# Experts' rounds of 32 tokens in four column tiles of TensorE, and the last merge weights requested by ScalarE

**Profiler page.** How to read it: one execution, slowest core, us unless ns; L and a number is a source line. 1 busy time by engine, 2 the same in 40 slices (tenths; PEclk the granted TensorE clock), 3 DMA queues, 4 the chain that set the end, 5 groups by cost and what they waited for, 6 DMA issues and landing times.

```text
span 2656.6 us, 38824 instructions
## 1 busy us (share of the span) xinstructions
PE 2461.8 (93%) x16446; PEld 1573.7 (59%) x16446; DVE 780.5 (29%) x1323; ACT 390.8 (15%) x861; POOL 87.9 (3%) x112
## 2 busy tenths in 40 slices
PE   6999988988999989888999798999999999999997
PEld 5999756666767878777888684333333333333332
DVE  5565631175254444000300002222222222222223
ACT  2100111321221200111100012111111111111111
POOL 0000000000000111000111000000000000000000
PEclk9999988899988999989899898999999999999998
DMA  5555422233323446222555734999999999999992
GB/s 153 145 170 173 132 79 64 64 102 107 96 66 105 140 116 182 67 81 65 146 160 186 274 127 178 403 405 403 398 399 404 403 402 403 404 403 400 398 404 115
DMA packets 339063, 592.74 MB, mean 223 GB/s; under 512 B 16944, under 2 KB 302000, under 8 KB 304864
## 3 DMA queue, kind: packets, MB, share of 16 engines
q1 hardware_dynamic: 316048, 566.16, 57.6%
q10 hardware_dynamic: 21616, 21.29, 2.4%
q0 software_dynamic: 1280, 3.54, 0.6%
HBM read 587.10 MB, written 3.87 MB: 222 GB/s over the span
## 4 chain that ended last, share of the span: by engine, by line
PE 87%; DVE 5%; DVEq 2%; DMA 2%; issue 2%; ACT 1%; ACTq 0%; POOL 0%; SPq 0%; POOLq 0%
PE bank L1683 29%; PE bank L1375 17%; PE bank L1708 9%; PE bank L1400 8%; PE bank L1354 5%; PE bank L1334 4%; PE bank L929 4%; PE bank L1342 1%; DMA arena<-in_w_out 1%; PE bank L819 1%; DVE arena L1577 1%; DVEq L1578 1%; DVEq L609 1%; DVE arena L558 1%; DVE arena L564 1%
## 5 line engine op out<-in xcount | busy, mean ns | idle before, releaser
L1683 PE MATMUL bank<-arena 128*128 128x256 f32 (+3 forms) x3712 | 864.2, 395 | 0.0
L1683 PEld LDWEIGHTS bank<-arena 128*128 128x128 f32 (+2 forms) x3712 | 713.1, 194 | 146.3 <-issue 27.7
L1375 PE MATMUL bank<-arena 128*64 128x512 f32 x2048 | 453.6, 595 | 0.0
L1375 PEld LDWEIGHTS bank<-arena 128*64 128x64 f32 x2048 | 141.4, 137 | 304.3 <-issue 304.3
L1577 DVE TENSOR_TENSOR arena<-arena,bank 128x512 f32<-128x512 f32 x264 | 169.7, 684 | 394.7 <-PE bank L1354 394.7
L1804 ACT ACTIVATE arena<-bank 128x256 f32<-128x256 f32 (+5 forms) x211 | 81.8, 388 | 1004.9 <-PE bank L1683 777.2
L1400 PE MATMUL bank<-arena 128*64 128x512 f32 x1024 | 226.8, 595 | 0.0
L1708 PE MATMUL bank<-tokens_upper,weights_upper 128*128 128x272 f32 (+3 forms) x624 | 181.8, 291 | 5.5 <-DVEq L1912 5.1
L1354 PE MATMUL bank<-arena 64*128 64x512 f32 x528 | 151.4, 651 | 32.3 <-DVEq L1578 31.5
L1708 PE MATMUL bank<-tokens_lower,weights_upper 128*128 128x272 f32 (+3 forms) x624 | 181.4, 291 | 0.0
L1708 PE MATMUL bank<-tokens_upper,weights_lower 128*128 128x272 f32 (+3 forms) x624 | 181.1, 290 | 0.0
(11 more groups left out here) (343 smaller groups left out, 1598.6 us busy)
## 6 DMA issues: line engine op xcount, KB each, us to landing
arena<-in_e_gate SPq DMA_DIRECT2D x64, 2048.0 KB, 7.7
arena<-in_e_up SPq DMA_DIRECT2D x64, 2048.0 KB, 12.2
arena<-in_e_down SPq DMA_DIRECT2D x64, 2048.0 KB, 11.7
arena<-in_w_in SPq DMA_DIRECT2D x116, 1024.0 KB, 5.2
arena<-in_w_branch SPq DMA_DIRECT2D x24, 1024.0 KB, 5.2
arena<-in_w_out ACTq DMA_DIRECT2D x16, 1024.0 KB, 7.6
arena<-in_w_q_up SPq DMA_DIRECT2D x8, 576.0 KB, 3.9
arena<-in_w_kv_up SPq DMA_DIRECT2D x4, 1024.0 KB, 4.9
```

Of the source, the lines that this page charges most:

```text
L1375: mm = pe.matmul(psum[2][64 * n:64 * n + 64, :], XGT[:, b, k, 64 * h:64 * h + 64], w[:, :, k, 256 * n:256 * n + 256], start=h == 0 and k = ...
L1683: mm = pe.matmul(psum[m % 2][0:rows, 0:cols], lhs, rhs, start=first, stop=last)
```

**Starting point.**

| what | value |
|---|---|
| median of three runs | 2657.76 us |
| the profiled execution, its own time | 2658.47 us |
| span of its profile | 2656.6 us |
| PE busy | 2461.8 us, 93% |
| DVE, ACT, POOL busy | 29%, 15%, 3% |
| moved over the DMA queues | 592.74 MB, mean 223 GB/s |
| chain that ended last | PE 87%, DVE 5%, DMA 2% |
| gate/up passes (L1375), in that chain | 17% |
| down passes (L1400), in that chain | 8% |
| expert loads: gate, up and down | 64 requests each of 2048 KB |

**Reference program.**

```python
def hybrid_mixer(h, w_in, gdn_p, mla_p, rwkv_p, w_branch, w_out, cos, sin):
    proj = h @ w_in
    ...
    y_a = gated_deltanet(...)
    y_b = mla(...)
    y_c = rwkv7_time_mix(...)
    gate = jax.nn.sigmoid(gate_logits.astype(F32)).reshape(B, T, N_BRANCH, D_MODEL)
    merged = (gate[:, :, 0] * (y_a @ w_branch[0])
              + gate[:, :, 1] * (y_b @ w_branch[1])
              + gate[:, :, 2] * (y_c @ w_branch[2]))
    return merged @ w_out

def hierarchical_moe(h, ...):
    g_top, g_idx = lax.top_k(xt @ w_rg + b_rg, 1)            # one of 4 groups
    e_top, e_idx = lax.top_k(e_in_group, TOP_K)              # two of its 8 experts
    gate_w = jax.nn.softmax(e_top, axis=-1) * p_group
    ...
    def expert_block(args):
        xb, e = args
        return (jax.nn.silu(xb @ w_gate[e]) * (xb @ w_up[e])) @ w_down[e]
    ...
    # x = x + mixer; x = x + moe(rmsnorm(x)); out = rmsnorm(x)[:, 16:]
```

**Patch.** CAP goes from 64 to 32. Gather, gate/up and down each use four column tiles of 32 tokens in place of two of 64; a tile of gate/up covers 128 columns of each matrix in place of 256, and gathered rows, hidden rows and results take half of their former width in SBUF. The results are spread back from four row tiles, and the four parts of a combine go in two pairs. The layout of gate and up in a slot gives each partition two runs of four rows in place of one run of eight. In the merges, SyncE stops at the 51st of the 72 merge loads and goes on to the experts; ScalarE requests the other 21 between its own evacuations. The count that lets the third expert slot be filled moves from the end of the merges to the block behind the 32nd, and from there on the gated blocks pass through a part of Y that is free by then.

```diff
--- before.py
+++ after.py
@@ -32,7 +32,7 @@
 EPS = 1e-6
 RLN_EPS = 64e-5
 NE, NG, EPG = 32, 4, 8
-CAP = 64
+CAP = 32
 IN0_BA = 4096
 IN0_CQ = IN0_BA + 16
 IN0_CKV = IN0_CQ + QL
@@ -708,6 +708,7 @@
         r_up, r_st, r_yo, r_yp = sem("rwkv_increments"), sem("rwkv_state"), sem("rwkv_chunk_kept"), sem("rwkv_chunk_out")
         r_yn, r_yt, r_v1, r_v2, r_y = sem("y_normed"), sem("y_turned"), sem("y_variance"), sem("y_root"), sem("rwkv_output")
         mg_done = sem("merged")
+        N_LATE = N_MERGE + 51
         xh, h2s = sem("residual_loaded"), sem("residual_added")
 
 
@@ -737,6 +738,8 @@
                 wb = w_branch[b].rearrange("(k p) n -> p k n", p=128)
                 for pair in range(4):
                     n = N_MERGE + 24 * turn + 12 * s + 3 * pair
+                    if n >= N_LATE:
+                        return
                     at = BR * s + 256 * pair
                     gate = IN0_GATE + D * b + at
                     load_w(n, win[:, :, gate:gate + 128], 16, 128)
@@ -888,10 +891,12 @@
                 merge_block(pe, u)
             pe.wait_ge(r_y, 1)
             pe.sem_inc(e_used, 2)
-            for u in range(32, 48):
+            merge_block(pe, 32)
+            pe.wait_ge(mg_done, 32)
+            pe.sem_inc(e_used, 1)
+            for u in range(33, 48):
                 merge_block(pe, u)
             pe.wait_ge(mg_done, 48)
-            pe.sem_inc(e_used, 1)
 
             def turn_sum(p):
 
@@ -959,10 +964,39 @@
 
         def merge_evac(act, u):
             m = M_MERGE + 2 * u
+            gb, bb = merge_pair(u)
             if u >= 2:
                 act.wait_ge(mg_done, u - 1)
-            evac(act, m, GB[:, u % 2, :], ACT.Sigmoid, cols=SEQ)
-            evac(act, m + 1, BB[:, u % 2, :], cols=SEQ)
+            evac(act, m, gb, ACT.Sigmoid, cols=SEQ)
+            q, odd = divmod(u, 2)
+            if odd:
+                late_load(act, 3 * (q + 2), m + 1)
+            else:
+                late_load(act, 3 * (q + 1) + 1, m + 1)
+            evac(act, m + 1, bb, cols=SEQ)
+            if odd:
+                late_load(act, 3 * (q + 1) + 2, m + 2)
+
+        def merge_pair(u):
+
+            if u < 32:
+                return GB[:, u % 2, :], BB[:, u % 2, :]
+            return Y[:, 0, u % 2, :], Y[:, 0, 2 + u % 2, :]
+
+        def late_load(act, at, products):
+
+            n = N_MERGE + at
+            if n < N_LATE or n >= N_OUT:
+                return
+            assert uses_with(n - 4) == products
+            pair, what = divmod(at - 48, 3)
+            col = 256 * pair + 128 * (what // 2)
+            if what == 1:
+                src = w_branch[BRANCHES[2]].rearrange("(k p) n -> p k n", p=128)[:, :, col:col + 256]
+            else:
+                gate = IN0_GATE + D * BRANCHES[2] + col
+                src = w_in.rearrange("(k p) n -> p k n", p=128)[:, :, gate:gate + 128]
+            act.dma_start(ring[:, n % 4, :].rearrange("p (k n) -> p k n", k=src.shape[1]), src).then_inc(wld[n % 4], 16)
 
         def out_load(act, p):
 
@@ -1207,12 +1241,13 @@
                                            rwkv_u.rearrange("(h c) (s t) -> h s c t", h=4, s=C)[h]).then_inc(q_ul, 16)
                     pool.wait_ge(pev, M_MERGE + 2 * u + 2)
                     dst = MG[:, j, :]
+                    gb, bb = merge_pair(u)
                     if turn == 0:
-                        pool.tensor_tensor(dst, GB[:, u % 2, :], BB[:, u % 2, :], ALU.mult).then_inc(mg_done, 1)
+                        pool.tensor_tensor(dst, gb, bb, ALU.mult).then_inc(mg_done, 1)
                     else:
-                        pool.tensor_tensor(BB[:, u % 2, :], GB[:, u % 2, :], BB[:, u % 2, :], ALU.mult)
+                        pool.tensor_tensor(bb, gb, bb, ALU.mult)
                         pool.drain()
-                        pool.tensor_tensor(dst, dst, BB[:, u % 2, :], ALU.add).then_inc(mg_done, 1)
+                        pool.tensor_tensor(dst, dst, bb, ALU.add).then_inc(mg_done, 1)
             pool.wait_ge(f_ld, 80)
             for p in range(8):
                 pool.wait_ge(h2s, 2 * p + 2)
@@ -1247,12 +1282,13 @@
         assert A_RS + 1192 + 64 <= A_RING + 8192
 
         SELT = view(A_RING + 8192 + 8192, 2, 2 * 128)
-        XG = view(A_RING + 5888, 1024)
-        YS = view(A_RING + 4864, 1024)
-        XGT = view(A_RING, 2, 8, 128)
-        SL = view(A_RING + 2048, 256)
-        AA = view(A_RING + 2304, 256)
-        ATT = view(A_RING + 2560, 2, 128)
+        XG = view(A_RING + 5888, 512)
+        YS = view(A_RING + 4864, 512)
+        XGT = view(A_RING, 2, 4, 128)
+        SL = view(A_RING + 2048, 128)
+        AA = view(A_RING + 2304, 128)
+        ATT = view(A_RING + 2560, 128)
+        MIX = (1, 3, 5, 6)
         A_E = 53200 - 4 * 8192
         ering = view(A_E, 4, 8192)
         NF = view(A_RING + 2816, D)
@@ -1270,8 +1306,7 @@
         x_t, x_gt, x_sl, x_a, x_tt, x_at = (sem("rows_turned"), sem("rows_turned_kept"), sem("silu_done"), sem("hidden_done"),
                                             sem("hidden_turned"), sem("hidden_turned_kept"))
         x_w, x_st = sem("weighted_rows"), sem("weighted_rows_turned_kept")
-        x_y1, x_y2, x_c, x_cd = (sem("result_kept_low"), sem("result_kept_high"), sem("results_by_token"),
-                                 sem("results_added_by_token"))
+        x_y, x_c, x_cd = sem("result_kept"), sem("results_by_token"), sem("results_added_by_token")
         z_nf, z_sm = sem("final_norm_loaded"), sem("results_added")
         z_rt, z_out, z_st = sem("final_roots"), sem("final_normed"), sem("stored")
 
@@ -1291,9 +1326,9 @@
                             sp.wait_ge(e_used, (r * (NE // 4) + i) * 12 + (c + 1))
                             slot = (c + 1) % 4
                             if part < 2:
-                                dst = ering[:, slot, :].rearrange("p (a j n) -> p a j n", a=2, j=8)
+                                dst = ering[:, slot, :].rearrange("p (a m n) -> p a m n", a=2, m=2)
                                 for a, w in enumerate((e_gate, e_up)):
-                                    src = w[ds(i * 4 + j, 1), 1024 * part:1024 * (part + 1), :].rearrange("e (p j) n -> p (e j) n", j=8)
+                                    src = w[ds(i * 4 + j, 1), 1024 * part:1024 * (part + 1), :].rearrange("e (m p j) n -> p (e m) (j n)", m=2, j=4)
                                     sp.dma_start(dst[:, a], src).then_inc(eld[slot], 16)
                             else:
                                 dst = ering[:, slot, :].rearrange("p (k n) -> p k n", k=4)
@@ -1328,31 +1363,29 @@
                 pe.wait_ge(x_sel, r * (NE + AHEAD) + n + 1)
                 if not (isinstance(r, int) and isinstance(n, int)):
                     pe.wait_ge(x_gt, at)
-                for q in range(2):
-                    for a in range(2):
-                        for m in range(2):
-                            mm = pe.matmul(psum[q][64 * m:64 * m + 64, :], SEL[:, buf, a, :], HN[:, a, 1024 * m + 512 * q:1024 * m + 512 * (q + 1)],
-                                           start=a == 0, stop=a == 1, tile_position=(0, 64 * m), skip_group_check=True)
+                for a in range(2):
+                    for m in range(4):
+                        mm = pe.matmul(psum[0][32 * m:32 * m + 32, :], SEL[:, buf, a, :], HN[:, a, 512 * m:512 * (m + 1)],
+                                       start=a == 0, stop=a == 1, tile_position=(0, 32 * m), skip_group_check=True)
                 mm.then_inc(x_gp, 1)
 
             def turn(r, n):
 
                 pe.wait_ge(x_gk, r * (NE + 1) + n + 1)
-                for j in range(8):
-                    mm = pe.transpose(psum[j // 4][:, 128 * (j % 4):128 * (j % 4) + 128], XG[:, j:1024:8], ident)
+                for j in range(4):
+                    mm = pe.transpose(psum[0][:, 128 * j:128 * j + 128], XG[:, j:512:4], ident)
                 mm.then_inc(x_t, 1)
 
             def combine(at, k, buf):
 
-                a, q = divmod(k, 2)
+                a, pair = divmod(k, 2)
                 if k == 0:
-                    pe.wait_ge(x_y1, at + 1)
-                    pe.wait_ge(x_y2, at + 1)
+                    pe.wait_ge(x_y, at + 1)
                     pe.wait_ge(x_st, at + 1)
                 pe.wait_ge(x_cd, at * 4 + (k + 1))
-                for m in range(2):
-                    mm = pe.matmul(psum[3 + 3 * m][:, :], SELT[64 * m:64 * m + 64, buf, 128 * a:128 * a + 128],
-                                   YS[64 * m:64 * m + 64, 512 * q:512 * (q + 1)], start=True, stop=True, tile_position=(64 * m, 0))
+                for m in (2 * pair, 2 * pair + 1):
+                    mm = pe.matmul(psum[MIX[m]][:, :], SELT[32 * m:32 * m + 32, buf, 128 * a:128 * a + 128],
+                                   YS[32 * m:32 * m + 32, :], start=True, stop=True, tile_position=(32 * m, 0))
                 mm.then_inc(x_c, 1)
 
             def one_round(r):
@@ -1364,42 +1397,42 @@
                         at = r * NE + i * 4 + j
```

(74 more changed lines are left out.)

**Effect.** New time over old: 0.9751, so faster.

The changed kernel takes 2589.18 us, the median of four runs (2585.04 to 2597.57), beside 2658.79 us for the kernel before in the same comparison: a ratio of 0.9751, 95% interval 0.9736 to 0.9766, so 2.5% or some 66 us faster (the two medians lie 69.6 us apart). The profiled execution took 2588.39 us, with a span of 2586.6 us, 70.0 less than before.

What follows compares the result with a forecast made beforehand. The prediction took DMA to become the expert stage's limit at about 411 GB/s, 30.6 us per expert. Its savings, 26 + 11 + 21 + 24 + 2 = 84 us, gave 2574 us, range 2550 to 2608.

Steps and rivals of the forecast that it cites:

- 26 us to be saved ahead of the experts: Around the merges: TensorE's 29.49 us wait for the first output weights goes, less a few microseconds of contention, net 26 us.
- one that was half of what it should be: Expert stage: at about 411 GB/s the 92 fills behind the first refill take 939 us instead of 960, saving 21 us.
- each pass takes half the time: Expert stage: gate/up, down and gather take half as long, 12 us off, about 18 us per expert with waits.
- DMA becomes the limit: Expert stage: DMA instead of TensorE sets the pace, at about 411 GB/s, 30.6 us per expert.
- TensorE's clock may fall: Expert stage: TensorE half idle, clock may fall below 1.00; 18 us of work in 30.6 leaves room.
- the refills start 11 us earlier: Start of the expert stage: slot refills, begun at 1643.3 us before, start 11 us earlier through shorter first-expert passes.
- TensorE ends 24 us closer behind the last fill: End of the expert stage: TensorE finishes some 5 us after the last fill instead of about 29, saving 24 us.
- the last combines save 2 us: End of the kernel: the shorter last combines give 2 us.
- The risk named as strongest, a second round over the experts: Expert stage: an expert with over 32 tokens forces a second round, adding about 980 us, near 3550 us.

**Why the prediction was right in its total and wrong in two of its terms.**

The forecast was 2574 us, range 2550 to 2608; the measured 2589 us lies in the range. The forecast gain of 84 us has one term with the wrong sign (26 us to be saved ahead of the experts, where 6 were lost) and one that was half of what it should be (21 us, where 40 were saved). They offset each other in part, and that is luck: with the first error alone the forecast would have come to 2606 us, at the edge of its range.

**The main cause of the outcome.** The kernel became 66 us faster because the expert stage shrank by 76 us (1048.7 to 972.3 us from the routing to the end, in the two traces), and that because TensorE no longer sets its pace: a gate/up pass, the multiplication by one slot of weights, takes 3.6 us instead of 7.02 at the same clock, so used slots come free early, the next fills are already queued, and the DMA engines run at 422 GB/s instead of 402. With the experts' part of the change alone the kernel took 2584.3 us against 2657.5. With the merges' part alone (the late requests by ScalarE and the early third slot, rounds of 64 tokens) it took 2663.8 us: that part costs 6 us.

**Said: with 32 tokens in four column tiles each pass takes half the time, and DMA becomes the limit.** Right. The timeline of one expert in the changed kernel (start and duration in us, engine and line, and in brackets the wait before and what ended it):

```profile
2003.72 3.66 PE L1410 MATMUL bank<-arena 128*32 128x256 f32 x64 [1.81 <-DMA arena<-in_e_up]
...
2007.99 1.14 PE L1387 MATMUL bank<-arena 32*128 32x512 f32 x8
...
2013.57 6.19 PE L1410 MATMUL bank<-arena 128*32 128x256 f32 x64 [4.44 <-DMA arena<-in_e_up]
...
2023.60 6.28 PE L1433 MATMUL bank<-arena 128*32 128x512 f32 x32 [2.57 <-DMA arena<-in_e_down]
```

A pass is 3.66 us, and 59 of the 64 gate/up passes and 31 of the 32 down passes wait for their weights. TensorE is busy 67% of the stage (538.71 of 800 us), at 29.8 us for the 12.58 MB of an expert at 422 GB/s: some 20 us of work per expert, where the prediction had 18. Four products of a combine take 1.14 us where two took 1.06 to 1.13. The Trainium skill's page "TensorEngine Tiling (Array Packing)", section "Theoretical Speedup", gives up to 4x for a small dimension of 32 or less and up to 2x for 64 or less; by that rule going from two tiles to four halves a pass, and the trace agrees (7.02 to 3.66 us).

**Said: TensorE's clock may fall, and there is room for it.** Right. The mean granted clock of the stage went from 1.00 to 0.84, a mix of the levels of 2.4 and 1.2 GHz; the passes of 6.19 and 6.28 us above follow waits of 4.44 and 2.57 us, and are what a pass costs when part of it is at the lower level: the granted clock was 0.50 over the first 3 us of each, and 1.00 in the pass of 3.66 us. It didn't slow the loads that set the pace, as the 422 GB/s ran on.

**Said: the DMA engines give 411 GB/s, so the 92 refills take 939 us instead of 960, and 21 us are saved.** The mechanism was right, the size too small. I took a mean between the 402 of the whole stage and the 416 of one full window; with the fills queued ahead it was 420 to 422 from 1700 to 2500 us. The last fill of the changed kernel had landed at 2561.8 us, after a first refill asked for at 1641.69: 920 us, so this term was 40 us. The median time from request to landing shows the queue; for the gate weights, with the number of requests, their size and that median, first before and then after:

```profile
arena<-in_e_gate SPq DMA_DIRECT2D x64, 2048.0 KB, 7.7
```

```profile
arena<-in_e_gate SPq DMA_DIRECT2D x64, 2048.0 KB, 29.2
```

A request waits longer, and yet the rate is higher. The kernel before shows the higher rate too where loads pile up: 418 GB/s from 1460 to 1480 us, while TensorE stood waiting for w_out. That the new layout in runs of 8 KB gave the rate is ruled out: with runs of 16 KB kept, it was 425 GB/s.

**Said: the refills start 11 us earlier, TensorE ends 24 us closer behind the last fill, the last combines save 2 us.** Right within 3 us each. From the start of the routing to the first refill it took 35.4 us (1643.27 - 1607.89) and takes 27.4 (1641.69 - 1614.30), 8 us less. The last down pass ended about 30 us after the last landing (2632.8 us against some 2603, as the kernel before moved only 1.32 MB after 2600 us in its next 20 us, about 3 us of work at its rate) and now ends 5.2 us after it (2567.05 - 2561.82), 25 us less. The tail behind it went from 23.8 to 19.5 us, 4 us less. 8 + 40 + 25 + 4 = 77 us, which is the 76 us of the stage. The last fill and the last down pass of the changed kernel:

```profile
2528.86 32.96 DMA arena<-in_e_down
...
2561.95 5.10 PE bank L1433 x32
```

**Said: the 29.49 us wait for the output weights goes, and a few microseconds are given back to contention: 26 us net.** This step failed, twice, and its cause was misread in one point: not 12.58 but 8.39 MB of expert weights had been requested ahead of w_out. First, 29.49 us was the chain's piece from the request of w_out to its landing; TensorE itself stood for 19.8 us of it, and that is all there was to win. Second, the price was not a few microseconds but 22.8: asking for 12.58 MB at once beside the merges only moves the stall. In the changed kernel it has two parts. ScalarE sits 30.04 us in the request of w_re, one of the router's weights, and meanwhile takes no product out; most likely its queue takes no more, which no trace shows directly. And the merge weights that it asked for land after 27.1 us instead of the median 5.3. With the router's requests moved from behind merge block 32 to behind block 40, away from the burst, the wait was 11.5 us, and with the three slots released one at a time, ahead of blocks 35, 38 and 41, it was 5.6 us and the kernel took 2570.5 us. That this is close to the forecast of 2574 is partly chance too, as the forecast had too much for the old wait and too little for the rate.

The Trainium skill bears on both parts, on the page "DMA: Bandwidth & Descriptors". Its section "Issuing engines are not separate DMA queues" says that requests of different engines run on the same 16 DMA engines, and that a second issuing engine saves the time to issue and no more. The trace agrees: a queue of its own didn't shield ScalarE's loads (27.1 us to landing). Its section "Queues, rings and completion order" says that a DMA engine takes turns between queues by the packet; no run here measured the turns themselves. The Trainium skill's page "Perfetto Trace Analysis" (section "Per-instruction lifecycle: what the profiler-reported window actually captures") says that the time of such a request in the profile ends when its descriptors are out, which is how the 30.04 us are read here: it is the engine's time and not that of the data. The trace agrees: the first expert requests took 0.4 to 1.4 us each, and the DMA engines were full for over 30 us behind them.

**The risk named as strongest, a second round over the experts, did not come.** The bytes moved stayed at 592.9 MB; a second round would have added some 400.

What stays open: how much of the 5.6 us wait that is left with the slots apart comes from the burst of 4.19 MB, whether the smaller portions or their later time did most there, and how the DMA engines share between the two queues.

**What to carry to other kernels.**

When compute and DMA both look full in a stage, halving the compute is still worth something beyond the nominal overlap: slots come free early, so the DMA queue never runs dry (402 to 422 GB/s here) and the compute behind the last load shrinks (30 to 5 us here). Before pricing a DMA piece of the chain, look at what the waiting engine itself lists as idle: 19.8 us of 29.5 here. And a large prefetch beside a running stage should be released in portions, away from small requests of an engine that has other work: the same 12.58 MB cost 22.8 us at once, and 5.6 us in three portions asked for after the small requests.

**What the runs showed of the hardware.**

A request of many small pieces can hold its issuing engine for as long as another queue's burst lasts: w_re, 256 KB in runs of 128 bytes, took 30.04 us to issue behind a burst of 12.58 MB and 27.43 us in the kernel with rounds of 64 tokens, and 3.99 to 4.50 us in three kernels with no burst about. It also held when the request was a 1 MB block of w_in in runs of 512 bytes (16.42 us).

The expert weights' reads ran at 422 GB/s in runs of 8 KB and at 425 GB/s where gate and up came in runs of 16 KB, over 800 us. With gate and up in twice as many pieces a request of SyncE for them took up to 7.99 us (median 4.57 for up) instead of a median of 0.38, and up to 1.73. No cost of it shows, as SyncE had nothing else to do.
